# Softmax sums from a column of ones in the values, in two attention stages of a four-layer kernel

## The edit

The values of both stages get a 65th column of ones behind the 64 columns of each head, set by GpSimd well before. The product with the exps then gives the row sums as a 65th column in PSUM. The exps no longer accumulate a sum. GpSimd's power and, in C, its product with the gates are gone; VectorE takes the reciprocal of the sums out of PSUM after each mix, in C multiplies by the gates, and then scales. The copies of the values out of PSUM write with a pitch of 65; in C the copy that held keys and values together becomes two on each of ScalarE and VectorE.

```diff
+VS = HD + 1
-        Y = sb("Y", [P, T, AB_IN])
+        Y = sb("Y", [P, T, Y_ALL])
-        va = sb("va", [P, T, 512])
+        va = sb("va", [P, T, A_HEADS * VS])
+        bv = Y[:, :, BV:BV + B_HEADS * VS].rearrange("p t (h e) -> p t h e", e=VS)
+        av = va[:, :, :].rearrange("p t (h e) -> p t h e", e=VS)
+        cv = Y[:, :, CVS:CVS + 4 * VS].rearrange("p t (h e) -> p t h e", e=VS)
...
# mix (TensorE)
-                    last = pe_pv(misc[:, a * P:(a + 1) * P], c_pt(st, a), v(a), HD)
+                    last = pe_pv(misc[:, a * T * VS:(a + 1) * T * VS], c_pt(st, a), v(a), VS)
...
# exponentials (ScalarE)
                         last = s_.activation(pb[:, c0:c0 + n], pb[:, c0:c0 + n], ACT.Exp, scale=-1.0,
-                                             bias=nbs[:, a, t:t + 1], accum_out=sus[:, a, t:t + 1])
+                                             bias=nbs[:, a, t:t + 1])
...
# the values' copies: AB as here, C in two pieces (ScalarE; VectorE alike)
-                    evac(act, G_VB, U_ABO, 0, Y[:, 0, BV:BV + GW], rr(N_A0), GW)
+                    evac(act, G_VB, U_ABO, 0, bv[:, 0, :, 0:HD], rr(N_A0), GW, view=by_head)
...
-            evac(act, G_C + 2, U_CK + 4, 0, Y[:, 0, CKS:CKS + GW], rr(N_A1), GW)
+            act.wait_ge(w_used, U_CK + 4)
+            s_.activation(Y[:, 0, CKS:CVS], acc[0][:, 0:2 * P], ACT.Copy, scale=rr(N_A1)[:, 0:1])
+            s_.activation(cv[:, 0, :, 0:HD], by_head(acc[0][:, 2 * P:GW]), ACT.Copy,
+                          scale=rr(N_A1)[:, 0:1]).then_inc(ev_act, 1)
...
# GpSimd
+            for t in range(T):
+                g.memset(bv[:, t, :, HD:VS], 1.0)
+                last = g.memset(av[:, t, :, HD:VS], 1.0)
+            last.then_inc(ones_set, 2)
...
-            def coefficients(st):
-
-                pool.wait_ge(s_exped, 2 * st + 2)
-                return g.tensor_tensor(c_stat(rs, st), c_stat(su, st),
-                                       mone[:, 0:1].unsqueeze(2).broadcast_to([P, 2, T]), ALU.pow)
-
-            for it in range(STEPS_AB):
-                coefficients(it).then_inc(s_coef, 1)
...
+            for t in range(T):
+                last = g.memset(cv[:, t, :, HD:VS], 1.0)
+            last.then_inc(ones_set, 1)
...
-                if it < STEPS_C:
-                    s_ = STEPS_AB + it
-                    pc_.link(coefficients(s_))
-                    g.tensor_tensor(c_stat(cf, s_), c_stat(rs, s_),
-                                    gate_t[:, :, 1:3, it].rearrange("p t b -> p b t"), ALU.mult).then_inc(s_coef, 1)
...
# scaled (VectorE)
-            def scaled(st, dst, coef):
+            def scaled(st, dst, gates=None):
 
                 dve.wait_ge(s_mixed, st + 1)
+                mixed = misc[:, 0:2 * T * VS].rearrange("p (a t e) -> p a t e", a=2, t=T)
+                sums = mixed[:, :, :, HD]
+                if gates is None:
+                    v_.reciprocal(c_stat(cf, st), sums).then_inc(s_coef, 1)
+                else:
+                    v_.reciprocal(c_stat(rs, st), sums).then_inc(s_recip, 1)
+                    dve.wait_ge(s_recip, st - STEPS_AB + 1)
+                    v_.tensor_tensor(c_stat(cf, st), c_stat(rs, st), gates, ALU.mult).then_inc(s_coef, 1)
                 dve.wait_ge(s_coef, st + 1)
-                v_.tensor_tensor(dst, misc[:, 0:2 * P].rearrange("p (a t d) -> p a t d", a=2, t=T),
-                                 c_stat(coef, st).unsqueeze(3).broadcast_to([P, 2, T, HD]),
+                v_.tensor_tensor(dst, mixed[:, :, :, 0:HD],
+                                 c_stat(cf, st).unsqueeze(3).broadcast_to([P, 2, T, HD]),
                                  ALU.mult).then_inc(s_scaled, 1)
...
# the callers: AB without gates, C with them
-                scaled(STEPS_AB + st, c_mix(st), cf)
+                scaled(STEPS_AB + st, c_mix(st), gate_t[:, :, 1:3, st].rearrange("p t b -> p b t"))
```

More of the change, by code:

```diff
@@ L42 @@
 C_CUT = (CKC, CQ, CQ + 512, CKS)
+VS = HD + 1
+Y_ALL = max(BV + B_HEADS * VS, CVS + 4 * VS)
 CMP_LEN, CMP_STRIDE = 32, 16
@@ L320, in program @@
             sem(f"l_{n}") for n in ("o_squared", "o_eps", "o_rsqrt", "o_done"))
+        ones_set, s_recip = sem("ones_set"), sem("s_recip")
         stored = sem("stored")
@@ L332, in rope_tab, with by_head @@
             return v.unsqueeze(2).broadcast_to([P, T, heads, HALF])
+        bv = Y[:, :, BV:BV + B_HEADS * VS].rearrange("p t (h e) -> p t h e", e=VS)
+        av = va[:, :, :].rearrange("p t (h e) -> p t h e", e=VS)
+        cv = Y[:, :, CVS:CVS + 4 * VS].rearrange("p t (h e) -> p t h e", e=VS)
+        def by_head(v):
+            return v.rearrange("p (h e) -> p h e", e=HD)
         def heads_of(ap, n):
@@ L995, in ab_values @@
                 if st < FOX:
-                    return lambda a: lambda s: Y[:, s, BV + HD * (2 * st + a):BV + HD * (2 * st + a + 1)]
+                    return lambda a: lambda s: bv[:, s, 2 * st + a, :]
                 i = st - FOX
-                return lambda a: lambda s: va[:, s, HD * (2 * i + a):HD * (2 * i + a + 1)]
+                return lambda a: lambda s: av[:, s, 2 * i + a, :]
             def ab_iter(it):
@@ L1011, in ab_iter @@
                     if it == DEEP + 1:
+                        pe.wait_ge(ones_set, 2)
                         pe.wait_ge(ev_act, left(G_ABO))
@@ L1168, in c_values @@
             def c_values(n):
-                return lambda a: lambda s: Y[:, s, (CVS, CVW)[a] + HD * (n % CG):(CVS, CVW)[a] + HD * (n % CG + 1)]
+                return lambda a: lambda s: cv[:, s, CG * a + n % CG, :]
             def compressed_scores(heads):
@@ L1197, in c_iter @@
                 if DEEP < it < STEPS_C:
+                    if it == DEEP + 1:
+                        pe.wait_ge(ones_set, 3)
                     mix(STEPS_AB + it - DEEP - 1, c_values(it - DEEP - 1))
@@ L1457, in exponentials @@
             def exponentials(st):
-                nbs, sus = c_stat(nb, st), c_stat(su, st)
+                nbs = c_stat(nb, st)
                 pb = probs[:, st % DEEP, :]
@@ L1592, in _ @@
                 if u == U_QB:
-                    evac(act, G_KV + 1, U_QB, 0, va[:, 0, :], rr(S_CKV), 512)
+                    evac(act, G_KV + 1, U_QB, 0, av[:, 0, :, 0:HD], rr(S_CKV), 512, view=by_head)
                 if U_QB <= u < U_QB + 4:
@@ L2209, in _ @@
                 if u == U_QB:
-                    evac(dve, G_KV + 1, U_QB, 1, va[:, 1, :], rr(S_CKV), 512)
+                    evac(dve, G_KV + 1, U_QB, 1, av[:, 1, :, 0:HD], rr(S_CKV), 512, view=by_head)
                 if U_QB < u <= U_QB + 4:
@@ L2227, in ab_scaled @@
             def ab_scaled(st):
-                scaled(st, o_tok[:, :, 2 * HD * st:2 * HD * (st + 1)].rearrange("p t (a d) -> p a t d", a=2), rs)
+                scaled(st, o_tok[:, :, 2 * HD * st:2 * HD * (st + 1)].rearrange("p t (a d) -> p a t d", a=2))
             for it in range(STEPS_AB + DEEP):
@@ L2246, in _ @@
                 if it == 0:
-                    evac(dve, G_VB, U_ABO, 1, Y[:, 1, BV:BV + GW], rr(N_A0), GW)
+                    evac(dve, G_VB, U_ABO, 1, bv[:, 1, :, 0:HD], rr(N_A0), GW, view=by_head)
                 if it == 1:
@@ L2350, in _ @@
                              ALU.mult).then_inc(dve_prep, 1)
-            evac(dve, G_C + 2, U_CK + 4, 1, Y[:, 1, CKS:CKS + GW], rr(N_A1), GW)
+            dve.wait_ge(w_used, U_CK + 4)
+            v_.tensor_scalar(Y[:, 1, CKS:CVS], acc[1][:, 0:2 * P], rr(N_A1)[:, 1:2], None, ALU.mult)
+            v_.tensor_scalar(cv[:, 1, :, 0:HD], by_head(acc[1][:, 2 * P:GW]), rr(N_A1)[:, 1:2], None,
+                             ALU.mult).then_inc(ev_dve, 1)
             dve.wait_ge(ev_act, left(G_C + 3))
```

## The computation

```python
def masked_softmax(s, valid):          # over the keys
    ...
# first layer ("AB"): 8 heads with a decay bias, 8 heads over selected keys
p = softmax(q @ k.T * scale + bias)    # [256 queries, up to 256 keys]
o = p @ v                              # head size 64
# second layer ("C"): 16 query heads, 2 key/value groups, per head two such
# mixes (selected keys, window) beside one over compressed keys
out = gb[..., 0:1] * o_c + gb[..., 1:2] * o_s + gb[..., 2:3] * o_w
```

## Baseline

| what | value |
|---|---|
| median of three runs | 911.95 us (911.56 to 912.22) |
| the profiled execution: time, span | 910.55 us, 908.8 us |
| granted TensorE clock, mean | 1.0 of full speed |
| busy share of the span: TensorE, VectorE, ScalarE, GpSimd | 98%, 72%, 57%, 15% |
| AB scaling (`scaled`, 8 times) runs from .. to | 100.0 to 121.1 us |
| C scaling (`scaled`, 16 times) runs from .. to | 383.3 to 437.2 us |

### Its profile

How to read it: one execution, slowest core, us unless ns; L and a number is a source line. 1 busy time by engine, 2 the same in 40 slices (tenths; PEclk the granted TensorE clock), 3 DMA queues, 4 the chain that set the end, 5 groups by cost and what they waited for, 6 DMA issues and landing times. The chain is left out here.

```text
span 908.8 us, 14849 instructions
## 1 busy us (share of the span) xinstructions
PE 889.5 (98%) x4780; PEld 738.9 (81%) x4780; DVE 654.1 (72%) x1307; ACT 513.6 (57%) x1019; POOL 132.8 (15%) x185
## 2 busy tenths in 40 slices
PE   8999999999999999998999999999999999999998
PEld 7878788888888888787888888888887778878876
DVE  4768756766666679787567666666876878777785
ACT  6653836444454466667455444444656666666573
POOL 1310300000000000366110000000430401400401
PEclk9999999999999999999999999999999999999999
DMA  9743143655555557101437555555464445454431
GB/s 336 230 149 108 38 149 128 225 192 194 188 185 186 190 179 239 41 2 65 145 116 231 189 192 191 192 185 186 142 217 151 139 139 177 149 182 144 162 116 47
DMA packets 41609, 145.75 MB, mean 160 GB/s; under 512 B 4688, under 2 KB 6224, under 8 KB 41552
## 3 DMA queue, kind: packets, MB, share of 16 engines
q1 hardware_dynamic: 41264, 144.93, 48.0%
q10 hardware_dynamic: 288, 0.07, 0.0%
HBM read 143.93 MB, written 1.05 MB: 160 GB/s over the span
## 5 line engine op out<-in xcount | busy, mean ns | idle before, releaser
L463 DVE TENSOR_TENSOR wl<-raw,wh 128x1024 fp32r<-128x1024 f32 (+2 forms) x270 | 329.8, 1225 | 97.2 <-ACT wh L458 93.2
L458 ACT ACTIVATE wh<-raw 128x1024 fp32r<-128x1024 f32 (+2 forms) x270 | 281.3, 1045 | 65.9 <-PE acc L355 43.7
L353 PE MATMUL acc<-wh,xhl 128*128 128x512 f32 (+1 forms) x472 | 190.7, 404 | 1.4 <-DVE wl L463 1.0
L355 PE MATMUL acc<-wh,xhl 128*128 128x512 f32 (+1 forms) x472 | 184.4, 391 | 0.0
L354 PE MATMUL acc<-wl,xhl 128*128 128x512 f32 (+1 forms) x472 | 183.8, 389 | 0.0
L353 PEld LDWEIGHTS acc<-wh,xhl 128*128 128x128 f32 x472 | 88.7, 188 | 25.8 <-issue 8.0
L355 PEld LDWEIGHTS acc<-wh,xhl 128*128 128x128 f32 x472 | 88.6, 188 | 19.2
L354 PEld LDWEIGHTS acc<-wl,xhl 128*128 128x128 f32 x472 | 88.8, 188 | 16.4
L353 PE MATMUL acc<-wh,hh 128*128 128x512 f32 x256 | 100.1, 391 | 0.0
L354 PE MATMUL acc<-wl,hh 128*128 128x512 f32 x256 | 100.0, 390 | 0.0
L355 PE MATMUL acc<-wh,hl 128*128 128x512 f32 x256 | 99.7, 389 | 0.0
(11 more groups left out here) (304 smaller groups left out, 1334.9 us busy)
## 6 DMA issues: line engine op xcount, KB each, us to landing
raw<-stream SPq DMA_DIRECT2D x266, 512.0 KB, 3.3
raw<-stream SPq DMA_DIRECT2D x4, 352.0 KB, 6.4
h<-x SPq DMA_DIRECT2D x4, 256.0 KB, 4.1
out<-h SPq DMA_DIRECT2D x3, 256.0 KB, 2.1
row<-rows SPq DMA_DIRECT2D x1, 700.0 KB, 9.4
probs<-sel SPq DMA_DIRECT2D x1, 512.0 KB, 8.2
cst<-consts SPq DMA_DIRECT2D x1, 507.0 KB, 7.6
out<-h SPq DMA_DIRECT2D x2, 128.0 KB, 2.0
```

Source lines behind the costliest of these rows:

```text
L353: nc.tensor.matmul(out_, ah, bh, start=start, stop=False, skip_group_check=True)
L355: return nc.tensor.matmul(out_, al, bh, start=False, stop=stop_, skip_group_check=True)
L458: nc.scalar.activation(used(u, wh[:, u % SPLIT, :]), used(u, raw[:, u % RAW, :]), ACT.Copy).then_inc(w_hi, 1)
L463: nc.vector.tensor_tensor(used(u, wl[:, u % SPLIT, :]), used(u, raw[:, u % RAW, :]), used(u, wh[:, u % SPLIT, :]).bitcast(F32), ALU.subtra ...
```

## On the chip

The kernel needs nearly the same time, 0.26% more.

The changed kernel is slower: 914.01 us, the median of 22 runs, against 911.55 us for the kernel before, run beside it. The ratio is 1.0026 (95% interval 1.0017 to 1.0035). The profiled execution has a span of 913.2 us and a mean granted TensorE clock of 0.993 of full speed; before it was 908.8 us and 1.000.

The account below looks back on a forecast made before the run. TensorE was taken to bound the kernel nearly everywhere, leaving only short waits in two attention stages. Terms -1.8 - 0.8 + 0.5 + 1.6 + 0.5 gave 0.0 us; leaning to 0.6 us gained, 911.4 us, range 908.3 to 914.2.

Parts of the forecast that it names:

- The gain from ScalarE in AB: AB stage: without accumulator reads ScalarE saves 2.9 us over 8 steps; TensorE's idle time caps the gain at about 1.8 us.
- The gain from ScalarE in C: C stage: ScalarE saves 5.8 us over 16 steps but is rarely last, so only 0.8 us gained.
- VectorE's cost: Reciprocal, product and hand-overs between mixes: 0.5 us lost in AB's last steps, 1.6 us where VectorE is late in C.
- The 65th column: Mixes of AB and C: at most 1/64 of 1.45 us added to each, 0.5 us over 24 steps.
- The 0.6 us for GpSimd's powers: Lean beyond the sum of 0.0 us: 0.6 us gained, since GpSimd's powers no longer run beside VectorE.
- The rival that led to about 915 us: VectorE's 0.45 us paid in most of C's 16 steps, AB gaining 1 us; slower by over 0.2% had chance 0.28.

## Review

### Why the prediction was wrong

The prediction was 911.4 us, 0.6 us gained on the 911.95 us of the first three runs, and no measurable change; the kernel became 2.5 us slower (911.55 to 914.01 us, medians of 22 runs each). The main cause is VectorE's added instructions, a reciprocal after every mix and in C a product with the gates. Put alone into the kernel before, with nothing else of the change, they cost 2.8 us at full clock (913.4 against 910.6 us). With only these instructions left out of the changed kernel it took 909.2 to 909.5 us at full clock, against 912.28 us with them. ("At full clock" means runs with a mean granted clock of 1.000, or 0.999 where there are few.)

The gain that was to pay for them was not there in AB. These are TensorE's four waits of over 0.12 us in AB in the kernel before, 1.74 us in all; the bracket names what ended each of them, and it is VectorE (DVE) every time:

```profile
96.50 0.52 PE L963 MATMUL ptp<-cst,probs 128*128 128x128 f32 x3 [0.74 <-DVE pt L2026]
...
109.20 1.52 PE L444 MATMUL misc<-va,pt 128*128 128x64 f32 x12 [0.27 <-DVE o_tok L2032]
...
111.91 0.52 PE L963 MATMUL ptp<-cst,probs 128*128 128x128 f32 x3 [0.42 <-DVE pt L2026]
...
114.85 0.52 PE L963 MATMUL ptp<-cst,probs 128*128 128x128 f32 x3 [0.31 <-DVE pt L2026]
```

- **The gain from ScalarE in AB was forecast as 1.8 us and is 0.1 us: the step that failed.** The prediction read from ScalarE's busy time, 7.97 of 8.00 us, that ScalarE is the engine for which TensorE waits, and let TensorE's idle time cap the gain. With only the accumulators dropped, ScalarE's busy time there fell to 6.87 us, while the four waits stayed at 0.74, 0.28, 0.41 and 0.31 us, all for VectorE, and AB ended 0.08 us earlier. The exps are taken two steps ahead of their transposes, and that lead hides them: in the kernel before, the exps of AB end 2.9 to 5.3 us before TensorE transposes them. Nor was ScalarE full for 20 us: it was busy 6.91 us in the 8 us before that stretch and 4.17 us in the 10 us behind it. A full engine with a lead on its consumer need not be the one that is last. The waits named in the trace, not the busy time, would have shown it.
- **The gain from ScalarE in C was forecast as 0.8 us and is 0.74 us.** It comes at two places, 0.37 us each, where other work of ScalarE (copies of queries at the first, of outputs at the second) came between the exps and the copy that TensorE waited for. At the second the wait was 1.19 us, and 0.82 us without the accumulators.
- **VectorE's cost was forecast as 0.5 us in AB and 1.6 us in C; it is 0.69 us and about 2 us** (the 2.8 us less AB's 0.69 us; the trace shows 1.5 us of it before a fall of the clock hides the rest). The mechanism was right. In the last steps of AB a mix waits for the scaling before it (0.49 us in place of 0.27 in one of them). In C VectorE is late around the compressed softmax: the transpose there waited 1.27 us in place of 0.88, and three steps lost 0.4 us each; near the end mixes wait for scalings again. The reciprocal took 0.18 us and the product 0.17 us, close to the estimate. The same instructions moved behind the scaling cost 1.0 us at full clock in place of 2.8 us, so that about two thirds of their price is their place between a mix and its scaling (two runs at full clock each).
- **The 65th column was priced at up to 0.5 us and costs nothing seen.** Twelve matmuls of a mix take 1.45 us with 64 columns and with 65. A weight load goes with each, and twelve of these take 1.42 us, which points to the loads as what sets the pace. The Trainium skill, in "TensorE: Matmul & The Clock Gate", section "LDWEIGHTS (loading the stationary operand)", gives about the number of columns divided by 1.2 in ns; an estimate by it is 107 ns for 128 columns, near the 118 ns that the trace shows for each of the twelve at full clock. At the lower clock twelve matmuls took 2.73 us, 228 ns each, for which that formula has no term.
- **The 0.6 us for GpSimd's powers is not seen in AB.** Dropping the accumulators alone, with the powers kept, and dropping accumulators and powers together gave the same gain there to within 0.02 us. At full clock the second took 0.2 to 0.6 us less; whether the powers are the reason stays open.
- **TensorE's clock was not in the sum at all.** At full clock the change costs 1.7 us, near what the parts add up to (2.8 less 0.9 for the accumulators is 1.9 us). The other 0.8 us between the medians goes with falls of the granted clock: the mean clock was below 0.998 in 12 of 22 runs after the change and in 7 of 70 of the kernel before. In the profiled run it fell to 0.50 twice in the C stage, a mix took 2.73 us there in place of 1.45 us, and the loss grew from 0.07 to 1.75 us within 33 matmuls. Not all of that is the clock: with VectorE's added instructions alone the same 33 matmuls lost 0.43 us at clock 1.00. Runs below 0.998 were 10 of 12 with VectorE's added instructions alone, 8 of 12 with these behind the scaling, 5 of 12 with only the accumulators dropped, and 2 of 12 in the changed kernel without VectorE's added instructions. So most of these falls go with VectorE's added instructions, and the accumulators' end may have a part. A shallower fall is no mark of the change: 28 of the 70 runs of the kernel before show 0.998, and took about 1.4 us more than those at full clock. Filling three of TensorE's waits in C with idle transposes left 2 of 12.

Which waits make the clock fall stays open. The sum of the waits does not tell: counting those over 0.12 us from 372 to 405 us, where the changed kernel's first fall begins, TensorE waited 2.4 us in the profiled run of the kernel before, which had no fall, and 2.5 us in that of the changed kernel. The longest of them was 0.88 us in the one and 1.27 us in the other; whether that decides was not tested by itself.

That 914.01 us lies inside the stated range of 908.3 to 914.2 us is no merit of the working, which forecast a small gain. The rival that led to about 915 us, VectorE's price in most of C's 16 steps with 1 us gained in AB, comes near the time by other terms: VectorE cost about 2 us in C and not 4.2, AB gained 0.1 us, and 0.8 us went with the clock.

### What to carry to other kernels

Before work is taken off a full engine, look in the trace for the waits that name it: an engine that works steps ahead of its consumer can be full and still never be last. A short instruction put between a producer and the one that frees its buffer costs its full time wherever the next use waits for that buffer (here about 0.22 us at each of three mixes in AB, for 0.18 us of reciprocal and its hand-over); if it must be on that engine, what can stand behind the release should. Where TensorE's clock falls in some of a kernel's runs, compare runs by their granted clock, since a loss at full clock and a loss by falls add up and have to be told apart.

### What was not expected of the hardware

TensorE's granted clock fell in the middle of a kernel whose TensorE is busy for 98% of the span, and not in every run: the same program took 911.97 to 912.69 us in the seven runs at 1.000 and up to 917.12 us in others. In windows wholly inside a fall the clock is 0.50 of full speed, and 1.00 outside; the values between, such as 0.65 and 0.72, are means over windows that hold both. The Trainium skill, in "TensorE: Matmul & The Clock Gate", section "What's actually happening", names these two levels, 1.2 and 2.4 GHz, and the traces here agree: 0.50 and 1.00.

In the kernel before, one of GpSimd's powers took 2.00 us, where most took about 1.0 us, while VectorE split weights beside it; that split took 1.41 us, where the mean of all is 1.225 us. The two rows of its timeline:

```profile
420.49 1.41 DVE L463 TENSOR_TENSOR wl<-raw,wh 128x1024 fp32r<-128x1024 f32 x1
420.78 2.00 POOL L1884 TENSOR_TENSOR rs<-su,mone 128x4 f32<-128x4 f32 x1
```

The powers were off the path, and their end brought no gain that could be told apart.
